# Eight conv taps of 16 channels in each matmul, one conv tile behind each of the last eight pairs of up chunks

## The edit

A matmul now takes eight taps of 16 channels. The rows are split into even and odd ones: `U` keeps both halves apart, a matmul reads 256 columns and writes 16 channels for both phases of the rows (32 partitions). A tile has again 32 matmuls, of 256 columns in place of 512. `UR` is made by 64 copies, each of 16 partitions with one run of 4344 bytes, and takes one region of `RX`. They are issued by SyncE ahead of chunks ug 2, uv 2, ug 3 and uv 3 (16 at each) and wait for the last tile of `conv_in`; for block 1 they are spread over 18 chunks. In block 0 GpSimd issues 40 and ScalarE 24, all behind the last tile of `conv_in`. For blocks 2 to 7, one conv tile stands behind each of the pairs 3 to 10 of the up chunks, ScalarE's evictions and GpSimd's sums stand there too, tile by tile; for blocks 0 and 1 the convolution stays a stage of its own. Evictions and SiLU are written as two activations of 256 columns. The SiLU's output goes to `BAM`, and 16 new copies of 64 KB (`conv_turn`) bring it into `BA` in the order of channels; `gate_co` waits for them, reads the two halves of the rows apart, and VectorE writes its result with a stride. Mean and deviation of the layer norm have 256 columns.

```diff
+def _conv_taps(cw):
+    z = np.zeros((1, 1024), np.float32)
+    w = np.concatenate([z, cw, z])
+    j = np.arange(8)[:, None, None]
+    g = np.arange(4)[None, :, None]
+    p = np.arange(2)[None, None, :]
+    a = w[8 * g + j - p + 1].reshape(8, 4, 2, 8, 8, 16)
+    return np.ascontiguousarray(a.transpose(0, 5, 3, 4, 1, 2).reshape(128, 512))
...
+        BAM = XFS[:, 2048:6144].rearrange("p (g f t) -> p f g t", g=2, f=8)
+        FC = XFS[:, 6144:10240].bitcast(F32).rearrange("p (s t) -> p s t", s=4)
+        BAF = BA[:].rearrange("p f t -> p (f t)")
+        BAV = BAF.rearrange("p (s f t) -> p f s t", s=2, f=8)
...
-        URA = RET[:, 11264:11264 + 8640].rearrange("p (s g t) -> p s g t", s=4, g=4)
-        URB = XFS[:, 0:8640].rearrange("p (s g t) -> p s g t", s=4, g=4)
-        UR = [URA, URB]
+        UR = RX[:, 11264:11264 + 17408].rearrange("p (g f t) -> p f g t", g=8, f=8)
...
+            def conv_tile(b, f, W):
+                key = ("dw", b, f)
+                if f == 0:
+                    if b == 0:
+                        pe.wait_ge(ur0_here, 640)
+                        pe.wait_ge(ur1_here, 384)
+                    else:
+                        pe.wait_ge(ur_here, 1024 * b)
+                bk = take(key)
+                for gg in range(2):
+                    for kq in range(4):
+                        for q in range(4):
+                            g = 2 * q + gg
+                            ins = pe.matmul(bk[32 * q:32 * q + 32, 256 * gg:256 * gg + 256], lhsT=W[:, (f % 2) * 32 + g * 4 + kq, :],
+                                            rhs=UR[:, f, g, 4 * kq:4 * kq + 256], start=kq == 0, stop=kq == 3)
+                ins.then_inc(P.full_sem(key), 1)
+
             def conv(b):
                 for f in range(8):
-                    key = ("dw", b, f)
                     if b == 0:
                         pe.wait_ge(cw_made, f // 2 + 1)
                         W = CWB[:, 64 * (f // 2):64 * (f // 2) + 64, :]
                     elif f % 2 == 0:
                         W = chunk(b, ("cw", f // 2), 64, ("dw", b, f + 1))
-                    if f % 4 == 0:
-                        if b == 0:
-                            pe.wait_ge(ur0_here[f // 4], 256)
-                        else:
-                            pe.wait_ge(ur_here[f // 4], 256 * b)
-                    bk = take(key)
-                    for kq in range(8):
-                        for g in range(4):
-                            ins = pe.matmul(bk[32 * g:32 * g + 32, :], lhsT=W[:, (f % 2) * 32 + g * 8 + kq, :],
-                                            rhs=UR[f // 4][:, f % 4, g, 4 * kq:4 * kq + 512], start=kq == 0, stop=kq == 7)
-                    ins.then_inc(P.full_sem(key), 1)
+                    conv_tile(b, f, W)
...
+                        pe.wait_ge(ba_here, 256 * (b + 1))
                     bk = take(("co", b, m))
-                    mm8(bk[:], Wc, cols, BA).then_inc(P.full_sem(("co", b, m)), 1)
+                    mm8(bk[:].rearrange("p (s t) -> p s t", s=2), Wc, cols, BAV).then_inc(P.full_sem(("co", b, m)), 1)
...
-                if b + 1 < nblk:
-                    conv(b + 1)
+                    if 1 <= b < nblk - 1 and jp >= 3:
+                        if jp % 2 == 1:
+                            Wc = chunk(b + 1, ("cw", (jp - 3) // 2), 64, ("dw", b + 1, jp - 2))
+                        conv_tile(b + 1, jp - 3, Wc)
+                if b == 0:
+                    conv(1)
...
+        def ur_rows(i):
+            g, j = i // 8, i % 8
+            n, lo = 11264 + 2176 * g, 2176 * (j % 2) + j // 2
+            return RX[16 * j:16 * j + 16, n:n + 2172], UM[16 * g:16 * g + 16, lo:lo + 2172]
...
-                act.activation(out=Y32[:, f, :], in_=bank(key)[:], func=AF.Identity, bias=pc("cdb", f)).then_inc(c_y, 1)
+                if b == 1 and f == 0:
+                    act.wait_ge(f_hid, NJ)
+                if b > 1 and f == 0 and b + 1 < nblk and not first(b + 1):
+                    act.wait_ge(u_kept, nonfirst(b + 1) + 1)
+                if b > 1 and f >= 2:
+                    act.wait_ge(sq_used, 6 * (b - 2) + max(f - 2, 1))
+                sq = SQR[:, f % 2, :] if b > 1 else SQS[b == 0][:, f, :]
+                for gg in range(2):
+                    hs = slice(256 * gg, 256 * gg + 256)
+                    ins = act.activation(out=Y32[:, f, hs], in_=bank(key)[:, hs], func=AF.Identity, bias=pc("cdb", 2 * f + gg))
+                ins.then_inc(c_y, 1)
                 if b == 0 and f == 0:
                     for tt in range(4):
...
-                act.activation(out=SQS[b == 0][:, f, :], in_=bank(key)[:], func=AF.Square, bias=pc("cdb", f)).then_inc(P.free_sem(key), 1)
+                for gg in range(2):
+                    hs = slice(256 * gg, 256 * gg + 256)
+                    ins = act.activation(out=sq[:, hs], in_=bank(key)[:, hs], func=AF.Square, bias=pc("cdb", 2 * f + gg))
+                ins.then_inc(P.free_sem(key), 1)
...
-                    act.activation(out=BA[:, f, :], in_=Y32[:, f, :], func=AF.Silu, bias=pc("clb", f), scale=pc("clg", f)).then_inc(c_silu, 1)
+                    for gg in range(2):
+                        n = 2 * f + gg
+                        ins = act.activation(out=BAM[:, f, gg, :], in_=Y32[:, f, 256 * gg:256 * gg + 256], func=AF.Silu,
+                                             bias=pc("clb", n), scale=pc("clg", n))
+                    ins.then_inc(c_silu, 1)
...
+            for i in range(40, 64):
+                act.dma_start(out=ur_rows(i)[0], in_=ur_rows(i)[1]).then_inc(ur1_here, 16)
...
+                    if 1 <= b < nblk - 1 and j % 2 == 1 and j >= 7:
+                        conv_out(b + 1, (j - 7) // 2)
...
-                stt(U[:, f, 30:542], FC[:, f % 4, :], 1.0, bank(key)[:], ALU.add, ALU.mult).then_inc(P.free_sem(key), 1)
+                stt(U[:, f, :, 15:271], FC[:, f % 4, :].rearrange("p (t s) -> p s t", s=2), 1.0,
+                    bank(key)[:].rearrange("p (t s) -> p s t", s=2), ALU.add, ALU.mult).then_inc(P.free_sem(key), 1)
...
+            def conv_sum(b, f):
+                if f == 0:
+                    return
+                pool.wait_ge(c_y, 8 * b + f + 1)
+                if f >= 2:
+                    settle()
+                    pool.wait_ge(sq_used, 6 * (b - 2) + f - 1)
+                ins = tt2(YSBU if f == 7 else YSU, YSU if f >= 2 else Y32[:, 0, :], Y32[:, f, :], ALU.add)
+                if f == 7:
+                    ins.then_inc(ys_made, 1)
+                else:
+                    step(ins)
+                pool.wait_ge(*P.freed(("dw", b, f)))
+                ins = tt2(QSBU if f == 7 else QSU, QSU if f >= 2 else SQR[:, 0, :], SQR[:, f % 2, :], ALU.add)
+                ins.then_inc(qs_made if f == 7 else sq_used, 1)
...
-                if half == 0:
-                    pool.wait_ge(*cast_done(6))
-                pool.wait_ge(*P.freed(("cv", 0, 3 + 4 * half)))
-                for k in range(16):
-                    g, tap = k // 4, k % 4
-                    pool.dma_start(out=UR[half][32 * tap:32 * tap + 32, :, g, :],
-                                   in_=U[32 * g:32 * g + 32, 4 * half:4 * half + 4, tap:tap + 540]).then_inc(ur0_here[half], 16)
+            pool.wait_ge(halo_u, 1)
+            pool.wait_ge(cw_made, 4)
+            pool.wait_ge(*cast_done(6))
+            pool.wait_ge(*P.freed(("cv", 0, 7)))
+            for i in range(40):
+                pool.dma_start(out=ur_rows(i)[0], in_=ur_rows(i)[1]).then_inc(ur0_here, 16)
...
-                if i % 16 == 0:
-                    sp.wait_ge(*P.freed(("cv", b, 3 + 4 * (i // 16))))
-                half, g, tap = i // 16, i // 4 % 4, i % 4
-                sp.dma_start(out=UR[half][32 * tap:32 * tap + 32, :, g, :],
-                             in_=U[32 * g:32 * g + 32, 4 * half:4 * half + 4, tap:tap + 540]).then_inc(ur_here[half], 16)
+                    sp.wait_ge(*P.freed(("cv", b, 7)))
+                sp.dma_start(out=ur_rows(i)[0], in_=ur_rows(i)[1]).then_inc(ur_here, 16)
+
+            def conv_turn(b, i):
+                if i == 0:
+                    sp.wait_ge(c_silu, 8 * (b + 1))
+                q, gg, ph = i // 4, i // 2 % 2, i % 2
+                r0, r1 = 32 * q + 16 * gg, 32 * q + 16 * ph
+                sp.dma_start(out=BAF[r0:r0 + 16, 2048 * ph:2048 * ph + 2048],
+                             in_=XFS[r1:r1 + 16, 2048 + 2048 * gg:4096 + 2048 * gg]).then_inc(ba_here, 16)
...
-                if name[0] in ("ug", "uv") and name[1] >= 3 and b + 1 < nblk:
-                    k = 2 * (name[1] - 3) + (name[0] == "uv")
-                    for i in range(2 * k, 2 * k + 2):
+                if name[0] in ("ug", "uv") and name[1] >= 2 and b + 1 < nblk:
+                    k, per = 2 * (name[1] - 2) + (name[0] == "uv"), 18 if b == 0 else 4
+                    for i in range(64 * k // per, min(64 * (k + 1) // per, 64)):
                         shift_copy(b + 1, i)
```

(50 more changed lines are left out.)

112 lines of the change are left out of this document (63 added, 49 removed).

## What the kernel has to compute

```python
SEQ = 2048; D_MODEL = 1024; CONV_CH = 1024; CONV_WIDTH = 31; FFN_HIDDEN = 2816
z = h @ w_in[i]
cv, cg, q, k, v, g, ga, gb = jnp.split(z, SPLIT_IDX, axis=-1)
u = cv * jax.nn.sigmoid(cg)
u = causal_depthwise_conv(u, conv_dw_w[i], conv_dw_b[i])     # 31 taps, each channel alone
u = jax.nn.silu(layer_norm(u, conv_ln_g[i], conv_ln_b[i]))   # over the 1024 channels
y_conv = u @ w_conv_o[i] + b_conv_o[i]
...                                                          # rotary, chunk retention -> y_ret
mix = jax.nn.sigmoid(ga + b_gate[i, 0]) * y_conv + jax.nn.sigmoid(gb + b_gate[i, 1]) * y_ret
h = layer_norm(DEEPNORM_ALPHA * h + mix @ w_out[i], ln1_g[i], ln1_b[i])
a = causal_depthwise_conv(h @ w_ffn_up[i], ffn_dw_w[i], ffn_dw_b[i])
a_gate, a_val = jnp.split(a, 2, axis=-1)
f = (jax.nn.silu(a_gate) * a_val) @ w_ffn_down[i]
e = (p[i] @ w_ple[i]) * jax.nn.sigmoid(h @ w_ple_gate[i] + b_ple_gate[i])
h = layer_norm(DEEPNORM_ALPHA * h + f + e, ln2_g[i], ln2_b[i])
```

## The kernel as it stood

| | before |
|---|---|
| median of three runs | 3157.26 us |
| the profiled execution, its own time and the span of its slowest core | 3163.09 us, 3161.5 us |
| spans of the eight cores, mean granted clock | 3141.0 to 3161.5 us, 0.978 to 0.979 |
| busy over the span: TensorE, VectorE, ScalarE, GpSimd | 93%, 61%, 43%, 40% |
| one steady run of up chunks, 1569 to 1645 us (76 us): TensorE, VectorE, ScalarE, GpSimd busy | 75.63, 64.45, 43.81, 25.47 us |
| DMA in the same stretch | 0.85 busy, 216 GB/s |
| conv and `pg` behind it, 1645 to 1677 us: TensorE, VectorE, ScalarE, GpSimd busy | 31.79, 16.63, 16.79, 19.95 us |
| DMA in the same stretch | 0.44 busy, 141 GB/s |

### Its profile

The page is one execution under the profiler, slowest core; times in us unless marked ns, Lnnn a source line. Parts: engine busy times, 40 slices in busy tenths (PEclk is TensorE's granted clock), DMA queues, the critical chain, the costliest instruction groups (busy, mean ns, idle before and its releaser), DMA issues.

```text
span 3161.5 us, 51362 instructions; the slowest of 8 cores (3141.0 to 3161.5 us)
## 1 busy us (share of the span) xinstructions
PE 2942.9 (93%) x15435; PEld 1362.1 (43%) x15710; DVE 1931.8 (61%) x3113; ACT 1352.4 (43%) x2045; POOL 1274.7 (40%) x1354
## 2 busy tenths in 40 slices
PE   4598777899999999999999999999999999999988
PEld 2244332344444444444444444444444444444433
DVE  4354655653777557764677637765576646774486
ACT  3585246543353425434263424534253433634151
POOL 6134113164343533365243633454332743434142
PEclk9799899999999999999999999999999999999989
DMA  8798898856665769577675767657694766656543
GB/s 274 275 331 295 312 295 301 288 185 207 184 180 174 222 199 208 178 216 193 202 208 158 217 215 198 185 177 198 208 218 165 217 209 183 188 181 166 193 125 139
DMA packets 270621, 669.29 MB, mean 212 GB/s; under 512 B 99984, under 2 KB 130704, under 8 KB 258192
## 3 DMA queue, kind: packets, MB, share of 16 engines
q1 hardware_dynamic: 232368, 535.16, 57.9%
q0 software_dynamic: 24304, 81.01, 7.9%
q10 hardware_dynamic: 13680, 49.81, 4.0%
HBM read 528.29 MB, written 85.46 MB: 194 GB/s over the span
## 4 chain that ended last, share of the span: by engine, by line
PE 75%; DMA 9%; DVE 4%; POOL 4%; issue 3%; ACT 3%; SPq 0%; ACTq 0%; DVEq 0%; POOLq 0%
PE PS L471 35%; PE PS L569 11%; PE PS L778 8%; PE PS L697 6%; DMA Y<-weights 3%; PE PS L712 3%; PE PS L738 3%; PE PS L535 3%; POOL T L1548 2%; DMA RET<-weights 1%; ACT WR L811 1%; PE PS L622 1%; DMA SF<-weights 1%; PE PS L603 1%; PE PS L618 1%
## 5 line engine op out<-in xcount | busy, mean ns | idle before, releaser
L471 PE MATMUL PS<-BA,WR 128*128 128x512 bf16 x3256 | 738.4, 383 | 48.5 <-DVE FR L1118 34.3
L471 PE MATMUL PS<-BB,WR 128*128 128x512 bf16 x3012 | 688.7, 381 | 25.3 <-ACT BB L831 8.4
L1118 DVE SCALAR_TENSOR_TENSOR FR<-PS,PAR,FR 128x511 f32<-128x511 f32 x704 | 508.0, 746 | 74.5 <-ACT ZHT L1072 35.8
L471 PEld LDWEIGHTS PS<-BA,WR 128*128 128x128 bf16 x3328 | 327.2, 99 | 449.4 <-issue 68.2
L471 PEld LDWEIGHTS PS<-BB,WR 128*128 128x128 bf16 x3072 | 299.3, 98 | 377.6 <-issue 30.2
L569 PE MATMUL PS<-WR,BB 128*128 128x512 bf16 x1997 | 448.3, 381 | 7.9 <-DVE XFS L1115 2.7
L1548 POOL TENSOR_TENSOR RET<-FR 128x512 bf16<-128x512 f32 x176 | 224.3, 1274 | 500.0 <-ACT FR L1059 500.0
L1069 ACT ACTIVATE FR<-PS,PAR 128x512 f32<-128x512 f32 x352 | 272.9, 779 | 243.3 <-PE PS L471 214.4
L1548 POOL TENSOR_TENSOR RET<-XFS 128x512 bf16<-128x512 f32 x128 | 160.2, 1272 | 436.7 <-DVE XFS L1115 435.4
L569 PEld LDWEIGHTS PS<-WR,BB 128*128 128x128 bf16 x2048 | 200.4, 98 | 249.6 <-issue 13.9
L778 PE MATMUL PS<-WR,RET 128*128 128x512 bf16 x1290 | 288.0, 382 | 10.7 <-ACT WR L811 8.5
(11 more groups left out here) (154 smaller groups left out, 3620.8 us busy)
## 6 DMA issues: line engine op xcount, KB each, us to landing
WR<-weights_bf SPq DMA_DIRECT2D x651, 512.0 KB, 4.8
weights_bf<-WR ACTq DMA_DIRECT2D x95, 512.0 KB, 10.5
Y<-weights SPq DMA_DIRECT2D x32, 1024.0 KB, 10.5
RET<-weights SPq DMA_DIRECT2D x29, 1024.0 KB, 12.1
h_kept<-T POOLq DMA_DIRECT2D x32, 512.0 KB, 3.7
T<-h_kept SPq DMA_DIRECT2D x32, 512.0 KB, 7.7
GV<-rowvecs POOLq DMA_DIRECT2D x31, 512.0 KB, 6.8
RET<-UM SPq DMA_DIRECT2D x112, 135.0 KB, 6.8
```

Source lines behind the costliest of these rows:

```text
L471: ins = pe.matmul(out, lhsT=W[:, kt, cols], rhs=X[:, kt, :], start=kt == 0, stop=kt == 7)
L1118: return dve.scalar_tensor_tensor(out=out, in0=in0, scalar=scalar, in1=in1, op0=op0, op1=op1)
```

## On the chip

New time over old: 1.0576, so slower.

The changed kernel takes 3337.89 us, a median of four runs (3336.22 to 3339.54), against 3156.8 us before: a ratio of 1.0576, with a 95% interval from 1.0557 to 1.0594. It is 181 us slower, and outside the predicted range.

The account below looks back on a forecast made before the run. TensorE was taken to bound the kernel where the change acts. From 3156.8 us, 49 saved by shorter matmuls, less 15 of new idle time, plus 9 in block 0, made 43 us saved: 3114 us, range 3087 to 3146.

Parts of the forecast that it names:

- 49 us saved by shorter matmuls: Convolution of blocks 1 to 7: halved columns save 7 us of TensorE's path in each, 49 us together.
- 15 lost to the burst: Six interleaved blocks: copies landing during the up chunks cost 2 to 3 us of new idle time each, 15 us.
- 9 saved in block 0: Block 0: convolution ends 15 to 20 us earlier, weight loads and casts take back much, 9 us remain.
- 256 matmuls of 256 columns take about 7.2 us where 14.2 stood: Convolution of a block: half the columns, same matmuls and weight loads, four strips side by side, about 7.2 us.
- That saves 7 us of TensorE's path in each of seven blocks: Blocks 1 to 7: the convolution's whole saving lies on TensorE's path, 7 us each, 49 us together.
- Setting the conv tiles between the up chunks saves no TensorE time by itself: Up chunks of the interleaved blocks: interleaving alone saves no TensorE time and costs something through the copies.
- The burst of copies ahead of the weights: Up chunks of six blocks: 6.5 to 7 MB at about 280 GB/s take 23 to 25 us, 2 to 3 idle.
- In block 0 long runs in two queues end the convolution 15 to 20 us earlier: Block 0: 64 long runs, though started later, end the convolution 15 to 20 us earlier; 9 us remain.
- Strongest way to a slower kernel: Six blocks: weights 10 us or more late, matmuls still 13 us per block, about 3185 us; slower by over 0.2%: 0.07.
- Evictions and sums fit beside the up chunks: Up chunks: VectorE is not loaded further, ScalarE gets 2 us more for each pair of 7.8 us.
- the turning copies cost nothing: New turning copies: a hundred microseconds pass before they are read, so they cost nothing.

## Looking back

### Why the prediction was wrong

Predicted were 3114 us (3087 to 3146) and a gain; measured were 3337.89 us, 181 us slower than before.

**The main cause.** In each of six blocks the 64 copies that make the convolution's input stand in SyncE's queue ahead of weights that TensorE needs 14 to 21 us after the up chunks start. In the block looked at, TensorE waits 12.9 and 13.8 us for these weights, and its next 64 matmuls take 3.9 us longer, at a mean granted clock of 0.81 and 0.75. Such a block takes 390.5 us where it took 365.2, which makes 152 of the 174 us between the profiled spans. Two bounds lie over each other here, and either suffices: SyncE spends 0.65 us on each issue, 41 us for 64; and the bytes keep the DMA engines 0.76 busy over 45 us, weight loads included, since copies of 16 partitions are slow. With the copies' rows cut to 544 bytes but all 64 issues left, the kernel took 3340.5 us; with the same bytes in eight copies of 16 partitions, 3388.0 us; with eight copies of 16 rows of 544 bytes, 3154.0 us; with the same bytes in eight copies of all 128 partitions, 3163.5 us. Even these two are only level with the kernel before (3159.6 and 3161.1 us beside them), as block 0 still loses over 20 us.

**The sum.** Forecast were 49 us saved by shorter matmuls, 15 lost to the burst and 9 saved in block 0. Measured between the profiled spans were 152 us lost in the six interleaved blocks, and 22 lost before the heads of block 1, the shorter matmuls included in both.

**Step by step.**

- *256 matmuls of 256 columns take about 7.2 us where 14.2 stood.* Nearly right: 7.65 us as a stage of its own, eight times 0.99 us when interleaved, so the time of a matmul fell almost with its columns.
- *That saves 7 us of TensorE's path in each of seven blocks.* Right only where the tiles are interleaved, and a little less there: the form without the copies' cost gained 5.6 us a block. With the convolution left as a stage behind the up chunks and the copies spread, the block took 365.3 us, as before. The old stage of 14.2 us had hidden part of ScalarE's evictions and GpSimd's sums; with 7.65 us they reach further into the per-layer gate behind it, which went from 17.5 to 24.7 us.
- *Setting the conv tiles between the up chunks saves no TensorE time by itself.* Wrong for that reason: it is what turns the shorter matmuls into a gain, since the evictions and sums run beside the up chunks.
- *The burst of copies ahead of the weights: the copies and the weights due with them, 6.5 to 7 MB, come at 280 GB/s in 23 to 25 us, so 2 to 3 us of idle time a block.* This is the step that failed: 26.7 us of idle time and 3.9 us at the lower clock. It took the rate of weight loads for the rate of copies, and took issuing for free. The trace before had the price of an issue, 1.27 us of SyncE for two copies, spread two by two between the weight loads; multiplied by 64 it is 41 us. And while the burst ran, 139 GB/s moved and not 280; with eight copies of 16 partitions the DMA engines were full at 138.
- *In block 0 long runs in two queues end the convolution 15 to 20 us earlier, and 9 us of it remain.* This step failed as well. The convolution ended 10 us later (136.4 against 126.3 us) and the retention's heads started 18 us later on the slowest core of each; as means of the eight cores 16 and 24.5 us later. All copies wait there for the last tile of the input and then go through full DMA queues: from 60 to 128 us the rate was 260 GB/s, where the kernel before moved 312. With block 0's copies cut to 544 bytes a row the heads came 21 us earlier (mean of four cores), so the bytes make most of it. That their 16 partitions are the reason is likely from the later blocks (below), but no run shows it in block 0.
- *Strongest way to a slower kernel: the burst holds back the weights by 10 us or more in six blocks, while the matmuls still need 13 us; about 3185 us.* The first half happened, at 30.6 us a block; the second didn't. The figure doesn't come out of its own terms either: 60 us lost in six blocks, less 8 us of shorter matmuls and 9 us in block 0, are 3200 us.
- *Evictions and sums fit beside the up chunks; the turning copies cost nothing.* With eight short copies in place of the 64 it came out so: no waits in the interleaved stage, and 359.6 us a block with the turning copies in it.

**Why 16 partitions are slow.** With the same bytes, length of runs and number of copies, eight copies of 16 partitions gave 3388.0 us and full DMA engines at 138 GB/s, eight copies of 128 partitions 3163.5 us and full DMA engines at 361 GB/s, weight loads included in both. In 6 us with 16-partition copies and no burst of weights, 104 GB/s moved. The Trainium skill, "SBUF — State Buffer", section "Door 1: The DMA port swizzle (why `[64,N]` ≈ `[32,N]`)", says that DMA bandwidth depends on how many of 16 ports the partitions reach, that partitions 0 to 15 reach 4 of them, and gives 104 GB/s measured there for 1 MiB, against 328 GB/s for 128 partitions. This case's trace agrees with the first figure, 104 GB/s; its 361 GB/s for the wide copies lie somewhat above the second, with weight loads in them. By the same table of the Trainium skill ("SBUF — State Buffer", Door 1) the copies before the change, of 32 partitions, reached 8 ports; no run here shows their rate alone. The change halved the partitions of a copy along with making its runs four times as long.

**Issues from several engines.** The Trainium skill, "DMA: Bandwidth & Descriptors", section "Issuing engines are not separate DMA queues", says that starting DMAs from more engines saves only the sequencer's time, which it calls usually small beside the DMA itself. Here it wasn't small: 0.65 us an issue for 16 rows of 4344 bytes, 41 us for 64, while the DMA engines had 34 us of work in the same stretch (0.76 of 45 us, weight loads included). Splitting the issues over two engines alone would leave that second bound. This split wasn't tried in the steady blocks.

**What stays open.** About 11 us that block 0 loses between the start of its heads and the end of the block, and how the 64 copies could be fewer and wider with the right rows.

### What to carry to other kernels

Price a burst of DMAs three times before it is put ahead of anything that is due: the issuing engine's time for each (take it from its timeline and multiply), the rate of just this shape of copy (not that of the large loads), and the time of what stands behind it in the same queue. Look at how many partitions a copy touches: the same runs of 4344 bytes filled the DMA engines at 138 GB/s over 16 partitions and at 361 GB/s over 128. What the longer runs were worth against the older ones no run isolates. And when a stage is made shorter, ask what it had been hiding: the matmuls here were halved, and only with the evictions and sums beside other work was that a gain, of 5.6 us a block.

### What the runs showed that was not expected

- A full DMA queue holds up the engine that issues: with eight copies of 543 KB on 16 partitions the issue of one weight load took SyncE 4.85 us, where it takes 0.3 to 0.5 us in the kernel before. Eight issues in place of 64 didn't free SyncE.
- The two bounds hid each other. Taking away either alone (the bytes: 3340.5 us; the issues: 3388.0 us) changed nothing or made it worse, and both together gave back 184 us. The run with short copies alone would have cleared the bytes, the run with fewer copies alone the issues.
- DMA engines that read as full can move very different amounts: 138 GB/s at 0.99 busy and 361 GB/s at 0.98, by the partitions of the copies among them.
- A matmul of 32 columns of weights and 256 columns of rows, with its weight load, costs 31 ns in a tile (0.99 us for 32) where one of 512 columns cost 55 ns (14.2 us for 256): neither weight loads nor the number of matmuls kept the time up.
